# Low parts written over their weight chunks and a ring of eight; attention maps turned, scaled and summed in one matmul; other steps reordered

## The chip, the cores and the metric

The kernel runs on the 8 cores of one Trainium2 chip. The time is device microseconds of the slowest core for one launch. All arithmetic that counts is float32; products that must be exact to float32 are made from a high part and a low part of each operand in the format that the program calls `fp32r`.

## The reference, cut to what matters

One layer of a decoder serves a prompt of 512 tokens and 8 samples of 8 tokens. Two mixers share one input projection.

```
mod = silu(c) @ w_ada + b_ada;  shift, scale, gate = split(mod)
h = rmsnorm(x) * (1 + scale) + shift
u = h @ w_in      # q_a k_a v_a z_a | q_m k_m v_m o_m z_m | i_m f_m | g_a g_m
att = softmax(q1 k1 + alibi) v - lam * softmax(q2 k2 + alibi) v      # 8 heads, two maps each
hm  = mlstm(q_m, k_m, v_m, i_m, f_m)                                 # 4 heads
y_a = (rmsnorm_heads(att) * (1 - lam_init) * silu(z_a)) @ w_br_a
y_m = (sigmoid(o_m) * rmsnorm_heads(hm) * silu(z_m)) @ w_br_m
y = (sigmoid(g_a) * y_a + sigmoid(g_m) * y_m) @ w_out
out = x + gate * rmsnorm(y)       # also: keys, values and the mLSTM state
```

## The kernel before

Each core holds all 512 prompt tokens and its own sample as columns (T = 520) for the keys, and owns 64 prompt rows and 8 sample rows (NQ = 72) for everything else. Five programs, one per engine, are written out in order and meet by semaphores.

**The stream of weights.** Weights come as chunks of 128 x 1024 floats (512 KB). The list `STREAM` gives the order of the loads: modulation chunks ("ada", n) and weight chunks ("w", m). SyncE walks through it, waits until the slot of a load is free, and issues it; whatever stands behind a waiting load waits too. Up to the last tile the ring is `RAW` slots in `raw` and four in `wide_slots`; from the first own chunk on it is `raw` alone. A modulation chunk is used by TensorE as it is and frees its slot then (`ada_used`). A weight chunk is copied by ScalarE to a high part `w_hi` (`split_hi`), VectorE subtracts it to a low part `w_lo` (`split_lo`), and the slot is free at once (`lo_dve`), since TensorE reads only the two parts. ScalarE may overwrite `w_hi` of chunk m when TensorE has used chunk m (`used(m)`). Both splits run `AHEAD` = 3 chunks in front of TensorE; `SPLIT` = 4 places hold the parts.

**The stages.** (1) Squares of x on ScalarE, their sums on TensorE, `rinv`; 16 modulation chunks. (2) Key groups g = 0 to 7: in group g TensorE makes eight key tiles (`key_product`, 12 matmuls each) from weight chunks 2g (tiles 0 to 3) and 2g+1 (tiles 4 to 7), and between them the eight modulation chunks of block g+2, two behind every even tile. `mod_columns` turns a finished block, VectorE and ScalarE make the input h of the next group from it. (3) Tiles 8 to 13 (mLSTM keys, values), weight chunks 16 to 27, with the last 32 modulation chunks placed by `GATE_CH` as three, three and two behind each three chunks; `ada_rows` on ScalarE copies a finished block. (4) Own chunks s = 0 to 247, six matmuls each, in blocks of eight, with the side work placed by step numbers: gates (`S_GATES`, `S_ROWS`), stabiliser rows (`S_D`), weights of the state (`S_WK`), turned queries (`S_TQM`), four mLSTM heads (`S_MLS`, step 5), keys of the cache (`S_KT`), sample scores (`S_SC`), eight attention heads (`S_ATT`, step 7). In an attention head VectorE scales both maps of the head by their sums and `rinv_k`, TensorE turns them by four transposes (`weights_t`), VectorE adds the two and takes the low part (`am_lo`). (5) Steps 120 to 167 mix (`mixed_rows`, `mixed_values`). (6) The tail: sample outputs and state (`S_PV`), norms (`S_NORM`), turned products (`S_TP`), the branches `ym` and `ya`, the merge (`merged_t`) and `out`.

In a program each step s does its splits first (ahead of chunk s by `AHEAD`) and then the side work of that step, so a side operation on VectorE comes behind the split of its step.

Of the kernel before, what the change touches and what calls it, by code (L numbers as in the profile page):

```python
# [25 lines left out]
P = 128  # L26
# [46 lines left out]
GATE_CH = (3, 3, 2)  # L73
# [42 lines left out]
S_RS = S_ATT + ATT_STEP * HA + 3  # L116
S_XV = XV0
S_PV = XV0 + 3 * KT + 2
S_NORM = S_PV + 3
S_TP = S_NORM + 4  # L120
# [9 lines left out]
STREAM = [("ada", n) for n in range(4)] + [("w", 0)] + [("ada", n) for n in range(4, 2 * ADA_CH)] + [("w", 1)]  # L130
# [54 lines left out]
def build(nc):  # L185
# [34 lines left out]
    with ctx:  # L220

        regions = (("H", 2 * KT * T), ("KV", 16624), ("RAW", RAW * CHUNK), ("HI", SPLIT * CHUNK), ("LO", SPLIT * CHUNK),
# [27 lines left out]
        w_lo = sb("w_lo", "LO", [P, SPLIT, CHUNK], F32R)  # L250
# [13 lines left out]
        wide_slots = sb("wide_slots", "KV", [P, NT, CHUNK])  # L264
        at_m = at["KV"]
# [26 lines left out]
        sg_a = sb("sg_a", "KV", [NQ, D])  # L292
        vpage = sb("vpage", "KV", [P, PAGES, DATT], off=at_m)
# [9 lines left out]
        sq = sb("sq", "STAGE", [P, 2, T], off=0)  # L303
# [34 lines left out]
        kpage = sb("kpage", "H", [P, PAGES, DATT], off=at_mask)  # L338
# [24 lines left out]
        neg_half = sb("neg_half", "SMALL", [P, 8])  # L363

# [11 lines left out]
        m0c = sb("m0c", "SMALL", [NQ, HM])  # L376
# [3 lines left out]
        m0r = sb("m0r", "SMALL", [HM, 1])  # L380
# [5 lines left out]
        bif = sb("bif", "SMALL", [1, 8])  # L386
# [25 lines left out]
        def cc2(name, n_p=P):  # L412
# [12 lines left out]
        x_sq, ssq_ps, rinv_ready, xn_dve, xn_pool = sem("x_sq"), sem("ssq_ps"), sem("rinv_ready"), sem("xn_dve"), sem("xn_pool")  # L425
# [15 lines left out]
        ms_ps, p_ready, pt_ps, pt_hi, pt_lo, den_set = (  # L441
            sem("ms_ps"), sem("p_ready"), sem("pt_ps"), sem("pt_hi"), sem("pt_lo"), sem("den_set"))
# [56 lines left out]
        def _(sp):  # L499
# [34 lines left out]
        def _(pe):  # L534
# [28 lines left out]
            def kv_product(banks, kt, m, col, start, stop):  # L563
# [3 lines left out]
                for n, (w, h) in enumerate(((w_hi, h_hi), (w_hi, h_lo), (w_lo, h_hi))):  # L567
                    mm(a, w[:, m % SPLIT, c], h[:, kt, 0:HA_], start and n == 0, stop and n == 2)
                    done = mm(b, w[:, m % SPLIT, c], h[:, kt, HA_:T], start and n == 0, stop and n == 2)
# [11 lines left out]
            for kt in range(KT):  # L581
                pe.wait_ge(x_sq, kt + 1)
                mm(B6[:, 0:HA_], ones[:], sq[:, kt % 2, 0:HA_], kt == 0, kt == KT - 1)
                mm(B7[:, 0:HB_], ones[:], sq[:, kt % 2, HA_:T], kt == 0, kt == KT - 1).then_inc(ssq_ps, 1)
# [22 lines left out]
            for r in range(ADA_CH, 2 * ADA_CH):  # L607
                ada_chunk(r)
            for g in range(GROUPS):

                for t in range(KA_T):
                    key_product(g, t)
                    if g + 2 < ADA_SS and t % 2 == 0:
                        ada_chunk((g + 2) * ADA_CH + t)
                        ada_chunk((g + 2) * ADA_CH + t + 1)
                    if t == 1 and g + 1 < GROUPS:
                        mod_columns(g + 1)
# [38 lines left out]
            def own_chunk(s):  # L656
# [22 lines left out]
                for j in range(2):  # L679
# [32 lines left out]
            def mixed_values(kind, f):  # L712
# [10 lines left out]
                for h in heads:  # L723
# [4 lines left out]
                    mm(out, ax_hi[:, f % 2, at_h, :], w_lo[:, m % SPLIT, c], False, False)  # L728
# [10 lines left out]
            def gates_to_tokens():  # L739
# [3 lines left out]
                for i in range(NT + 1):  # L743
# [3 lines left out]
                    done = mm(out, ones[0:1, 0:n], bif[:], False, True)  # L747
# [81 lines left out]
            def mls_weights_t(hd):  # L829
# [91 lines left out]
            def weights_t(h):  # L921
# [7 lines left out]
                for i in range(NT):  # L929
                    done = nc.tensor.transpose(bank[4 + h % 2][:, i * P:(i + 1) * P], e_att[:, h % 2, i * P:(i + 1) * P], ident)  # L930
# [38 lines left out]
            for s in range(OWN_CH):  # L969
# [50 lines left out]
                for q in range(4):  # L1020
                    if s == after("ya", q) + 2:
# [13 lines left out]
        def _(act):  # L1035
# [20 lines left out]
            for kt in range(KT):  # L1056
# [915 lines left out]
```

## Time and profile before

| | |
|---|---|
| median of 3 runs | 798.76 us (798.48 to 802.17) |
| profiled execution | 795.07 us |
| its span, slowest core | 793.3 us (cores 787.3 to 793.3) |
| TensorE, VectorE, ScalarE busy | 90%, 68%, 50% of the span |
| moved by DMA | 203.39 MB, 256 GB/s on average |
| mean granted clock of the cores | 0.968 to 0.976 |

The span runs from the first to the last instruction of the slowest core. A group's mean is that of one instruction; matmuls overlap, so their means are longer than their distance.

### The profile page before, as it was taken

What the parts mean: (1) busy time and instruction counts of PE and PEld (TensorE: products, weight loads), DVE (VectorE), ACT (ScalarE), POOL (GpSimd) and SP (SyncE); (2) the same over time, 40 slices, a digit from 0 to 9 for tenths busy, and PEclk for the clock granted to TensorE, in tenths of its full rate; (3) what the DMA queues carried; (4) which work ended last, traced back from release to release, by engine and by line L of the source; (5) the groups of instructions that cost most, each with busy time, mean ns of one, the idle gap of its engine ahead of it and who ended that gap; (6) DMA issues with size and microseconds to landing.
All of it is one profiled execution on the core that took longest, in us unless ns stands there. A gap on an engine that the chain in (4) does not pass through costs nothing.

```text
span 793.3 us, 11264 instructions; the slowest of 8 cores (787.3 to 793.3 us)
## 1 busy us (share of the span) xinstructions
PE 712.0 (90%) x4369; PEld 505.8 (64%) x4369; DVE 537.2 (68%) x839; ACT 395.6 (50%) x569; POOL 68.8 (9%) x72
## 2 busy tenths in 40 slices
PE   5789999999989969899889888999999997978994
PEld 4247777897767854466455455569999744545662
DVE  0576766782111125899668999988999827888875
ACT  4432222412112135557556767667777625765772
POOL 0530000000000040110401000001212002000000
PEclk9999999999999979899999999999999998999998
DMA  8999999946658277578998899987777945999992
GB/s 261 338 331 312 309 315 330 317 128 226 218 191 255 86 247 226 196 245 272 311 295 279 276 279 292 310 272 220 217 231 232 267 164 173 291 329 303 289 324 98
DMA packets 56838, 203.39 MB, mean 256 GB/s; under 512 B 6824, under 2 KB 7080, under 8 KB 56072
## 3 DMA queue, kind: packets, MB, share of 16 engines
q1 hardware_dynamic: 55056, 195.92, 77.6%
q0 software_dynamic: 1728, 6.75, 2.7%
q8 instruction: 35, 0.57, 0.3%
q14 instruction: 19, 0.16, 0.1%
HBM read 200.86 MB, written 1.77 MB: 255 GB/s over the span
## 4 chain that ended last, share of the span: by engine, by line
PE 63%; DVE 16%; DMA 11%; ACT 5%; issue 3%; POOL 0%; SPq 0%; POOLq 0%; ACTq 0%
PE bank L536 60%; DVE w_lo L1284 9%; DMA raw<-w_own 5%; ACT w_hi L1039 3%; DMA raw<-w_kv 2%; DMA wide_slots<-w_ada 1%; DMA raw<-w_ada 1%; DMA x_n<-x_t 1%; DVE e_att L1646 1%; PE bank L560 1%; DMA wide_slots<-w_kv 1%; PE bank L930 1%; DVE mxs L1641 1%; DVE e_att L1638 1%; ACT junk L1039 0%
## 5 line engine op out<-in xcount | busy, mean ns | idle before, releaser
L1284 DVE TENSOR_TENSOR w_lo<-raw,w_hi 128x1024 fp32r<-128x1024 f32 (+1 forms) x269 | 318.1, 1203 | 116.8 <-ACT w_hi L1039 115.9
L1039 ACT ACTIVATE w_hi<-raw 128x1024 fp32r<-128x1024 f32 (+1 forms) x269 | 275.6, 1031 | 231.2 <-PE bank L536 123.4
L536 PE MATMUL bank<-w_hi,own_hi 128*72 128x512 f32 x272 | 117.9, 434 | 8.3 <-DVE w_lo L1284 7.5
L536 PE MATMUL bank<-w_hi,own_lo 128*72 128x512 f32 x272 | 111.1, 408 | 0.0
L536 PE MATMUL bank<-w_lo,own_hi 128*72 128x512 f32 x272 | 110.9, 408 | 0.0
L536 PE MATMUL bank<-h_hi,w_hi 128*128 128x256 f32 x448 | 94.6, 292 | 0.2 <-DVE h_lo L1330 0.2
L536 PE MATMUL bank<-h_lo,w_hi 128*128 128x256 f32 x448 | 90.2, 283 | 0.0
L536 PE MATMUL bank<-h_hi,w_lo 128*128 128x256 f32 x448 | 90.0, 282 | 0.0
L536 PEld LDWEIGHTS bank<-h_hi,w_hi 128*128 128x128 f32 x448 | 68.9, 188 | 31.1 <-DVE ka_t L1352 15.9
L536 PEld LDWEIGHTS bank<-h_hi,w_lo 128*128 128x128 f32 x448 | 69.4, 188 | 0.0
L536 PEld LDWEIGHTS bank<-h_lo,w_hi 128*128 128x128 f32 x448 | 69.4, 188 | 0.0
L536 PEld LDWEIGHTS bank<-w_hi,own_hi 128*72 128x72 f32 x272 | 40.2, 148 | 37.6 <-DVE w_lo L1284 9.5
L1352 DVE TENSOR_TENSOR ka_t<-ka_t,bank 128x256 f32<-128x256 f32 x112 | 42.4, 421 | 31.0 <-PE bank L536 30.3
L536 PEld LDWEIGHTS bank<-w_lo,own_hi 128*72 128x72 f32 x272 | 40.2, 148 | 26.4 <-issue 3.6
L536 PEld LDWEIGHTS bank<-w_hi,own_lo 128*72 128x72 f32 x272 | 40.4, 148 | 24.0 <-issue 4.8
L536 PE MATMUL bank<-w_hi,ax_hi 128*72 128x128 f32 (+1 forms) x192 | 42.9, 245 | 1.5 <-issue 0.9
L536 PE MATMUL bank<-w_lo,ax_hi 128*72 128x128 f32 (+1 forms) x192 | 43.3, 245 | 0.0
L536 PE MATMUL bank<-w_hi,ax_lo 128*72 128x128 f32 (+1 forms) x192 | 43.3, 245 | 0.0
L536 PE MATMUL bank<-raw,cpad 128*32 128x512 f32 x220 | 37.0, 626 | 4.1 <-DMA raw<-w_ada 3.9
L1039 ACT ACTIVATE h_hi<-x_n,mod,s 128x512 fp32r<-128x512 f32 (+1 forms) x32 | 16.7, 593 | 46.4 <-DVE s L1317 46.4
L1813 POOL TENSOR_TENSOR tmp<-own_hi,own_lo 128x96 f32<-128x96 f32 x16 | 19.4, 1213 | 168.8 <-DVE ax_lo L1670 168.8
L536 PE MATMUL bank<-wide_slots,cpad 128*32 128x512 f32 x164 | 28.1, 603 | 2.4 <-DMA wide_slots<-w_ada 2.1
(309 smaller groups left out, 986.6 us busy)
## 6 DMA issues: line engine op xcount, KB each, us to landing
raw<-w_own SPq DMA_DIRECT2D x232, 512.0 KB, 5.7
raw<-w_ada SPq DMA_DIRECT2D x55, 512.0 KB, 7.7
wide_slots<-w_ada SPq DMA_DIRECT2D x41, 512.0 KB, 11.8
raw<-w_kv SPq DMA_DIRECT2D x21, 512.0 KB, 5.8
x_n<-x_t SPq DMA_DIRECT2D x4, 1040.0 KB, 11.0
raw<-x_tok SPq DMA_DIRECT2D x16, 256.0 KB, 5.2
wide_slots<-w_kv SPq DMA_DIRECT2D x7, 512.0 KB, 5.6
mask<-mask POOLq DMA_DIRECT2D x1, 1480.0 KB, 9.0
```

The lines of the kernel that those rows point to most:

```text
L536: return nc.tensor.matmul(out, lhsT, rhs, start=start, stop=stop, skip_group_check=True)
L560: done = nc.tensor.transpose(B5[:, j * P:(j + 1) * P], rows[:, j * P:(j + 1) * P], ident)
L930: done = nc.tensor.transpose(bank[4 + h % 2][:, i * P:(i + 1) * P], e_att[:, h % 2, i * P:(i + 1) * P], ident)
L1039: return nc.scalar.activation(out, in_, func, **kw)
L1284: V.tensor_tensor(w_lo[:, m % SPLIT, 0:n], raw_of("w", m)[0][:, 0:n], w_hi[:, m % SPLIT, 0:n], ALU.subtract).then_inc(lo_dve, 1)
L1352: done = V.tensor_tensor(ka_t[:, t, cols], ka_t[:, t, cols], part, ALU.add)
L1638: V.scalar_tensor_tensor(e_att[:, r, 0:TP], cc2("distm"), -SLOPE[h] * DH ** 0.5, bank[6 + r][:], ALU.mult, ALU.add).then_inc(sc_used, 1)
L1641: link(V.tensor_reduce(mxs[:, r:r + 1], e_att[:, r, 0:TP], AX.X, ALU.max))
L1646: V.scalar_tensor_tensor(e_att[:, r, 0:TP], e_att[:, r, 0:TP], coef[:, r:r + 1], rinv_k[:], ALU.mult, ALU.mult).then_inc(comb_set, 1)
L1813: G.tensor_tensor(tmp[:, f % 2, :, OWN:NQ], *parts, ALU.add).then_inc(samp_set, 1)
```

## The change

The low part is written over the raw chunk (`raw_lo`, `wide_lo`), so there is no `w_lo`. Its room goes into slots: `RAW` is 8, `SPLIT` 6, `AHEAD` 5. SyncE waits for `used(j)` of a weight chunk where it waited for `lo_dve`.

```
-RAW = 6
-SPLIT = 4
+RAW = 8
+SPLIT = 6
-AHEAD = 3
+AHEAD = 5
-GATE_CH = (3, 3, 2)
+GATE_CH = (4, 4, 0)
-S_SMALL, S_GATES, S_ROWS, S_D = 0, 1, 5, 8
+S_GATES, S_ROWS, S_D = 1, 5, 9
-S_TQM = S_WK + 3
+S_TQM = S_WK + 5
-S_MLS, MLS_STEP = S_TQM + 2, 5
+S_MLS, MLS_STEP = S_TQM + 2, 4
-S_TQA = STATE_AT + 2
-S_KT = S_TQA + 9
+S_TQA = STATE_AT + 1
+S_KT = S_TQA + 2
-S_ATT, ATT_STEP = S_SC + 3, 7
+S_ATT, ATT_STEP = S_SC + 3, 8
-S_NORM = S_PV + 3
+S_NORM = S_PV + 1
...
-        if _g + 2 < ADA_SS:
+        if _g == 0:
+            STREAM += [("ada", ADA_CH + 2 * _t), ("ada", ADA_CH + 2 * _t + 1)]
+            if _t == 1:
+                STREAM.append(("w", 1))
+        elif _g + 2 < ADA_SS:
             STREAM.append(("ada", (_g + 2) * ADA_CH + _t))
-        if _g + 1 < GROUPS and _t % 4 == 1:
-            STREAM.append(("w", 2 * _g + 2 + _t // 4))
+        if _g + 1 < GROUPS and _t in ((3, 7) if _g else (5, 7)):
+            STREAM.append(("w", 2 * _g + 2 + (_t == 7)))
...
-                    sp.wait_ge(ada_used if was == "ada" else lo_dve, j + 1)
+                    sp.wait_ge(*((ada_used, j + 1) if was == "ada" else used(j)))
```

Group 0 of the keys starts after one modulation block and holds the next two (16 chunks). TensorE:

```
                     key_product(g, t)
-                    if g + 2 < ADA_SS and t % 2 == 0:
+                    if g == 0:
+                        ada_chunk(ADA_CH + 2 * t)
+                        ada_chunk(ADA_CH + 2 * t + 1)
+                    elif g + 2 < ADA_SS and t % 2 == 0:
                         ada_chunk((g + 2) * ADA_CH + t)
                         ada_chunk((g + 2) * ADA_CH + t + 1)
```

The squares of x are taken by ScalarE and VectorE, two tiles each of four, and added, so TensorE sums 8 tiles and not 16. GpSimd's small loads (`m0c`, `m0r`, `bif`, `prow`, `pages`) are issued at the very start, and its products of x with `rinv` wait for `h_lo_made` >= 2. `kpage` has room of its own and is gathered right behind the state's load; `vpage` is gathered where both were. `ada_rows` is one chunk earlier in stage 3.

The maps are no longer scaled by VectorE before they are turned. A selection of 128 x 64, scaled by the row's coefficient, is the moving side of the matmul that turns them, and `rinv` of each key (a column, `rinv_c`, made once) is applied behind it:

```
-                        V.scalar_tensor_tensor(e_att[:, r, 0:TP], e_att[:, r, 0:TP], coef[:, r:r + 1], rinv_k[:], ALU.mult,
-                                               ALU.mult).then_inc(comb_set, 1)
+                        V.tensor_scalar(comb_p[:, r, :], cc2("sel_p"), coef[:, r:r + 1], None, ALU.mult).then_inc(comb_set, 1)
...
-                        maps = bank[4 + r][:].rearrange("p (i c q) -> p i q c", i=NT, c=2)
-                        V.tensor_reduce(a_w[:, r, :].rearrange("p (i q) -> p i q", i=NT), maps, AX.X, ALU.add).then_inc(at_set, 1)
+                        V.tensor_tensor(a_w[:, r, :].rearrange("p (i q) -> p i q", i=NT),
+                                        bank[4 + r][:, 0:NT * OWN].rearrange("p (i q) -> p i q", i=NT), bc(rinv_c[:], OWN),
+                                        ALU.mult).then_inc(at_set, 1)
...
-                    done = nc.tensor.transpose(bank[4 + h % 2][:, i * P:(i + 1) * P], e_att[:, h % 2, i * P:(i + 1) * P], ident)
+                    done = mm(bank[4 + h % 2][:, i * OWN:(i + 1) * OWN], e_att[:, h % 2, i * P:(i + 1) * P], comb_p[:, h % 2, :])
```

High and low part of a head's map are one instruction each where they were four. The mLSTM heads drop their scaling by `rinv_k` and get `mls_scaled` instead. In the tail the norm of the mLSTM heads is computed, rooted and applied apart from that of attention (steps 171 to 175 where it was 173 and 174), and the merge's turn is one step later.

Where the loads wait, in the order of SyncE's program. Before, in the middle of the key groups; `lo_dve` is the low part that VectorE has written, `ada_used` a modulation chunk that TensorE has used:

```order
L518 DMA raw<-w_kv 128x1024 [waits lo_dve]
L516 DMA raw<-w_ada 128x1024 [waits ada_used] x4
L518 DMA raw<-w_kv 128x1024 [waits lo_dve]
L516 DMA wide_slots<-w_ada 128x1024 [waits ada_used] x4
L518 DMA raw<-w_kv 128x1024 [waits lo_dve]
```

After, at the same place; `ka_ps` counts key tiles that TensorE has finished:

```order
L533 DMA wide_slots<-w_ada 128x1024 [waits ka_ps]
L533 DMA wide_slots<-w_ada 128x1024 [waits ada_used]
L533 DMA raw<-w_ada 128x1024 [waits ada_used]
L535 DMA raw<-w_kv 128x1024 [waits ada_used]
L533 DMA raw<-w_ada 128x1024 [waits ada_used]
L533 DMA raw<-w_ada 128x1024 [waits ka_ps]
```

The load that waited for a weight chunk was a weight chunk again, for the group after the next; now it is a modulation chunk, and it waits for tiles. On TensorE, tile 4 of group 1 in the changed kernel and what stands behind it (`raw_ready10` is the slot that w2 leaves, `lo_dve` the low part of w3):

```order
L553 MATMUL bank<-h_hi,w_hi 128x256 [waits ka_sum,lo_dve]
L553 MATMUL bank<-h_hi,w_hi 128x264
...
L553 MATMUL bank<-h_hi,raw_lo 128x264
L553 MATMUL bank<-wide_slots,cpad 32x512 [waits raw_ready9]
L553 MATMUL bank<-wide_slots,cpad 32x512
L553 MATMUL bank<-wide_slots,cpad 32x512 [waits raw_ready10]
L553 MATMUL bank<-wide_slots,cpad 32x512
```

Tile 3 of group 1, just ahead of these rows, is the last that reads w2; one tile and one modulation chunk (ada 28) stand between it and ada 29.

VectorE in one attention head, before:

```order
L1508 TENSOR_TENSOR coef<-coef,sgn 128x1 [waits dve_chain]
L1646 SCALAR_TENSOR_TENSOR e_att<-e_att,coef,rinv_k 128x512 [waits dve_chain]
L1284 TENSOR_TENSOR w_lo<-raw,w_hi 128x1024 [waits hi_ready] x2
L1652 TENSOR_REDUCE a_w<-bank 128x256 [waits at_ps]
L1284 TENSOR_TENSOR w_lo<-raw,w_hi 128x1024 [waits hi_ready]
L1656 TENSOR_TENSOR am_lo<-a_w,am_hi 128x2x32 [waits am_hi_set]
L1656 TENSOR_TENSOR am_lo<-a_w,am_hi 128x2x32 x3
```

and in the changed kernel:

```order
L1536 TENSOR_TENSOR coef<-coef,sgn 128x1 [waits dve_chain]
L1675 TENSOR_SCALAR comb_p<-c_95,coef 128x64 [waits dve_chain]
L1302 TENSOR_TENSOR raw_lo<-raw,w_hi 128x1024 [waits hi_ready] x2
L1679 TENSOR_TENSOR a_w<-bank,rinv_c 128x256 [waits at_ps]
L1302 TENSOR_TENSOR raw_lo<-raw,w_hi 128x1024 [waits hi_ready]
L1684 TENSOR_TENSOR am_lo<-a_w,am_hi 128x8x32 [waits am_hi_set]
```

The product over 512 columns is a scaled selection of 64, the sum of maps a product over 256, and four subtractions are one.

## Rows read from the trace of the kernel before

**Rows 1.** The page: the span, and TensorE's busy time, share and instructions.

```profile
span 793.3 us, 11264 instructions; the slowest of 8 cores (787.3 to 793.3 us)
PE 712.0 (90%) x4369; PEld 505.8 (64%) x4369; DVE 537.2 (68%) x839; ACT 395.6 (50%) x569; POOL 68.8 (9%) x72
```

**Rows 2.** Busy time by stage; last: granted clock, DMA share, GB/s.

```profile
67.00:84.00 17.00, 17.00 (x136) 13.09 (x135) 11.57 (x28) 4.70 (x7) 0.00 (x0) 1.00 1.00 308
151.00:162.50 11.50, 11.50 (x98) 11.50 (x97) 9.32 (x25) 4.94 (x7) 1.59 (x2) 1.00 0.93 330
285.00:321.00 36.00, 28.16 (x123) 17.08 (x123) 15.99 (x31) 13.44 (x17) 5.62 (x10) 0.79 0.71 233
321.00:350.00 29.00, 24.84 (x117) 15.02 (x116) 25.67 (x52) 16.99 (x28) 5.77 (x4) 0.90 0.60 189
350.00:392.00 42.00, 40.99 (x197) 25.35 (x197) 36.90 (x61) 28.21 (x46) 8.27 (x7) 1.00 0.94 292
392.00:413.00 21.00, 14.71 (x62) 8.76 (x60) 11.14 (x12) 11.81 (x13) 0.00 (x0) 0.92 0.99 304
413.00:534.00 121.00, 109.76 (x476) 66.64 (x477) 111.24 (x172) 81.80 (x127) 2.06 (x3) 1.00 0.91 285
676.00:738.00 62.00, 51.92 (x221) 29.92 (x222) 52.18 (x58) 40.14 (x44) 0.00 (x0) 0.97 0.94 304
738.00:783.00 45.00, 45.00 (x215) 28.77 (x212) 34.00 (x30) 31.49 (x38) 0.00 (x0) 1.00 0.84 274
```

The columns behind the length are TensorE, its weight loads, VectorE, ScalarE and GpSimd.

**Rows 3.** SyncE's timeline in the key groups: start, length, load issued.

```profile
80.45 0.33 SPq L518 DMA_DIRECT2D raw<-w_kv  x1
97.19 0.33 SPq L518 DMA_DIRECT2D raw<-w_kv  x1
```

**Rows 4.** Line 518's loads issued from 181 to 250 us.

```profile
L518 SPq DMA_DIRECT2D raw<-w_kv x6: 327/328/328, 181.3 to 249.7; - x6
...
DMA to landing us min/median/max: 3.6/5.1/7.3
```

**Rows 5.** Waits, 150 to 285 us: total, times, longest.

```profile
PE bank L560 <- ACT rows L1039: 5.2, 3, 3.0
```

**Rows 6.** Stretches behind and in a gap, columns as in rows 2.

```profile
231.00:235.00 4.00, 4.00 (x17) 0.96 (x16) 0.48 (x1) 0.26 (x1) 0.00 (x0) 0.57 0.02 6
...
285.00:291.00 6.00, 0.04 (x1) 0.00 (x0) 1.86 (x3) 1.06 (x1) 1.54 (x3) 0.84 0.98 333
291.00:299.00 8.00, 7.91 (x30) 6.07 (x31) 0.93 (x6) 2.87 (x4) 4.08 (x7) 0.50 0.52 174
```

**Rows 7.** Timeline of VectorE and ScalarE around group 0: start, length.

```profile
28.83 5.80 DVE L1299 TENSOR_TENSOR x_n<-x_n,rinv 128x520 f32<-128x520 f32 x4 [8.99 <-ACT rinv L1039]
...
35.15 0.60 ACT L1039 ACTIVATE rows<-bank 128x512 f32<-128x512 f32 x1 [5.47 <-PE bank L536]
...
61.69 0.70 DVE L1330 TENSOR_TENSOR h_lo<-h_tmp,h_hi 128x520 fp32r<-128x520 f32 x1
...
68.52 0.76 DVE L1352 TENSOR_TENSOR ka_t<-ka_t,bank 128x256 f32<-128x256 f32 x2 [0.67 <-PE bank L536]
```

**Rows 8.** The page's loads: count, KB each, median us to landing.

```profile
mask<-mask POOLq DMA_DIRECT2D x1, 1480.0 KB, 9.0
```

**Rows 9.** TensorE's waits over the span: total, times, longest.

```profile
PE bank L940 <- DVE hm L1688: 5.5, 1, 5.5
...
PE bank L794 <- DVE qsm L1592: 3.7, 1, 3.7
```

**Rows 10.** VectorE's groups, 410 to 535 us: busy us, mean ns, idle before.

```profile
L1646 DVE SCALAR_TENSOR_TENSOR e_att<-e_att,coef,rinv_k 128x512 f32<-128x512 f32 x8 | 6.0, 751 | 0.3
...
L1652 DVE TENSOR_REDUCE a_w<-bank 128x256 f32<-128x512 f32 x8 | 5.5, 684 | 0.0
...
L1631 DVE TENSOR_SCALAR comb<-c,coef 128x64 f32<-128x64 f32 x1 | 0.3, 254 | 0.0
```

**Rows 11.** The page's groups, same columns.

```profile
L1352 DVE TENSOR_TENSOR ka_t<-ka_t,bank 128x256 f32<-128x256 f32 x112 | 42.4, 421 | 31.0 <-PE bank L536 30.3
```

More of the change, by code:

```diff
@@ L477, in pair, with lo_of @@
             return (B2, B3) if hd % 2 == 0 else (B6, B7)
+        def lo_of(m):
+            slot = SLOT[AT_STREAM[("w", m)]]
+            return raw_lo[:, slot] if slot < RAW else wide_lo[:, slot - RAW, :]
         def raw_of(kind, i):
@@ L580, in _ @@
             pe.wait_ge(ones_set, 1)
[L581 to L584, printed above, removed]
+            for j in range(KT // 2):
+                pe.wait_ge(sq_sum, j // 2 + 1)
+                mm(B6[:, 0:HA_], ones[:], sq[:, j, 0:HA_], j == 0, j == KT // 2 - 1)
+                mm(B7[:, 0:HB_], ones[:], sq[:, j, HA_:T], j == 0, j == KT // 2 - 1).then_inc(ssq_ps, 1)
             def key_product(g, t):
@@ L746, in gates_to_tokens @@
                     mm(out, gfi[:, i * P:i * P + n], cc1("ifsel")[0:16, :], True, False)
-                    done = mm(out, ones[0:1, 0:n], bif[:], False, True)
+                    mm(out, ones[0:1, 0:n], bif[:], False, True)
+                pe.wait_ge(kept_set, 1)
+                for i in range(NT):
+                    done = mm(B4[:, 200 + i:201 + i], rinv_k[0:1, i * P:(i + 1) * P], ones[0:1, 0:1])
                 done.then_inc(gate_ps, 1)
@@ L1020, in _ @@
                 for q in range(4):
-                    if s == after("ya", q) + 2:
+                    if s == after("ya", q) + 3:
                         merged_t(q)
@@ L1255, in _ @@
                 for q in range(4):
-                    if s == after("ya", q) + 2:
+                    if s == after("ya", q) + 3:
                         act.wait_ge(yt_ps, q + 1)
@@ L1293, in _ @@
             V.tensor_scalar(cpad[:, :, 0:2], c_th[:], 0.5, None, ALU.mult).then_inc(c_d, 1)
+            for n in range(4):
+                d = sq_d[:, 2 * n:2 * n + 2, :]
+                dve.wait_ge(x_in[n], 16)
+                link(V.tensor_tensor(d, x_n[:, 4 * n + 2:4 * n + 4, :], x_n[:, 4 * n + 2:4 * n + 4, :], ALU.mult))
+                dve.wait_ge(x_sq, n + 1)
+                V.tensor_tensor(sq[:, 2 * n:2 * n + 2, :], sq[:, 2 * n:2 * n + 2, :], d, ALU.add).then_inc(sq_sum, 1)
             dve.wait_ge(in_vec, 16)
@@ L1708, in _ @@
                 for q in range(4):
-                    if s == after("ya", q) + 3:
+                    if s == after("ya", q) + 4:
                         for j in range(2):
@@ L1736, in link @@
                 pool.wait_ge(pool_chain, chain[0])
+            link(G.memset(m0c[:], 0.0))
+            pool.dma_start(m0c[OWN:NQ, :], m0_row.to_broadcast([TS, HM])).then_inc(in_m0, 16)
+            pool.dma_start(m0r[:], m0_col).then_inc(in_m0, 16)
+            pool.dma_start(bif[:], b_if).then_inc(in_m0, 16)
+            pool.dma_start(prow_sb[:], prow).then_inc(in_page, 16)
+            pool.dma_start(page_b[:], pages.to_broadcast([P, PAGES])).then_inc(in_page, 16)
+            pool.wait_ge(in_page, 32)
+            link(G.tensor_scalar(idx[:], page_b[:], P, None, ALU.mult))
+            link(G.tensor_tensor(idx[:], idx[:], prow_sb[:].to_broadcast([P, PAGES]), ALU.add))
             pool.wait_ge(rinv_ready, 1)
@@ L1777, in _ @@
             pool.wait_ge(ktok_out, 16)
+            pool.wait_ge(ada_used, ADA_BLOCKS * ADA_CH)
+            for pg in range(PAGES):
+                pool.indirect_dma_start(kpage[:, pg, :], None, cache_k, bass.IndirectOffsetOnAxis(ap=idx[:, pg:pg + 1], axis=0)).then_inc(in_kpage, 16)
             G.memset(qbd[:], 0.0).then_inc(zeroed, 1)
@@ L1871, in consts @@
     put("sdist", np.where(sd >= 0, sd, -NEG))
+    put("sel_p", np.tile(np.eye(OWN), (2, 1)))
     sel = np.zeros((P, OWN))
```

162 lines of the change are left out of this document (79 added, 83 removed).

## The prediction

> **What bounds the kernel now.** I read the page first. The span is 793.3 us and the profiled execution took 795.07 us; the median of the three runs shown is 798.76 us, 3.7 us above it, so I work out a difference against the profiled execution and add it to the median. TensorE is busy 712.0 us, 90% of the span [rows 1]. So the time is TensorE's own work plus 81 us of gaps, start and end with them, plus what it loses at half clock. The split into stages says which other engine causes a gap [rows 2]. In the key groups TensorE is full (17.0 of 17 us) and the DMA engines are nearly full as well, 308 GB/s at a share of 1.00. From 285 to 350 us TensorE waits, and its granted clock is 0.79 and 0.90 on average. From 350 to 534 us VectorE is as full as TensorE (36.9 of 42 us, 111.2 of 121 us) and the DMA share is 0.91 to 0.99. Three resources are near their limits there. The last stage, 32 chunks of `out` in 45.0 us, shows what a chunk costs TensorE when nothing is late: 1.4 us.
>
> **The rule for slots, and what it does to the key groups.** Before, a weight chunk's slot in `raw` is free as soon as VectorE has written its low part elsewhere. Now the low part stands in the slot, so it is free only when TensorE has used the chunk. SyncE's loads are issued in order, so everything behind waits too. What matters is the distance between that release and the first use of what comes into the slot. The ring has 12 places and the key groups consume 10 loads each. The modulation chunk that follows w2 in its slot is ada 29. w2 is released after tile 3 of group 1. TensorE then does tile 4, ada 28, and wants ada 29: the order rows show it. From 151 us on eight tiles take 11.5 us, so a tile costs 1.44 us [rows 2]. A group with modulation chunks takes 97.19 − 80.45 = 16.74 us [rows 3], so a modulation chunk costs (16.74 − 0.5 − 11.5) / 8 = 0.59 us, with 0.5 us for the group's transposes. The load has 1.44 + 0.59 = 2.0 us. The nearest rows for its landing are the nine first-of-a-burst loads between 181 and 250 us, with the DMA engines idle before most: 3.6 us at least, 5.1 us median, 7.3 us at most [rows 4]. TensorE stands still for 5.1 − 2.0 = 3.1 us. The pattern comes back every half group, from ada 29 to ada 61: nine times, 9 × 3.1 = 28 us.
>
> A gap of 3 us has a price behind it. Where TensorE waited 3.0 us [rows 5], the four microseconds after had a mean granted clock of 0.57, most of them the lower level, 1.2 instead of 2.4 GHz: 4 × 0.43 = 1.7 us lost [rows 6]. I count 1.7 us behind seven of nine, since two of the nine landings (3.6 and 3.9 us) would leave a gap under 2 us: 12 us. Together **+40 us**; bounds: landing 3.6 us and no clock loss, 9 × 1.6 = 14 us; landing 7.3 us, 9 × (5.3 + 1.7) = 63 us.
>
> The Trainium skill (DMA: Bandwidth & Descriptors, Anatomy of one DMA) fits one transfer as 2.0 us plus its bytes at 436 GB/s, for the GpSimd path. For 524,288 bytes that is an estimate of 3.2 us, and nine waits of 1.2 us would be 11 us. The rows above have no landing as short as that.
>
> **The first group.** SyncE's twelve first loads need no wait, the squares are shared by ScalarE and VectorE, and GpSimd begins its products later, so VectorE's steps before group 0 should not take double time (its four products of 128x520 with `rinv` took 5.80 us beside GpSimd's, a subtraction of that size alone 0.70 us [rows 7]). Eight modulation chunks (4.7 us) leave the stretch between the first `rows` at 35.15 us [rows 7] and group 0. I put the start of group 0 at 39 us instead of 47. It now holds 16 modulation chunks: 8 × 1.44 + 16 × 0.59 + 0.6 = 21.6 us, to 60.6 us. There ada 22 waits for w1's slot, released by tile 7 just ahead of it: no time at all to hide 5.1 us, 1.7 us of clock, 1.2 us for the last pair, and about 1.5 us since nine loads share one burst: 70 us, where group 1 began at 67: its first sum stands at 68.52, a tile later [rows 7]. **+3 us** (−4 to +6).
>
> **Tiles after the keys.** Here the four-by-four placing gives every load more than two chunks of time and `rows` is copied one chunk earlier, in front of the late load. TensorE's waits for ScalarE's `rows` were 5.2 us [rows 5], one of them with the 1.7 us behind it: **−7 us** (−4 to −8).
>
> **Own chunks up to the mixing stage.** Term by term. The small loads for the gates move from GpSimd's late stretch to the very start: the 6.0 us gap goes, and with it half of the 8.0 us at clock 0.50 behind it [rows 6], −10 us. At the start they are a few KB on GpSimd's queue, ahead of work that waits for `rinv` anyway. But GpSimd's queue then issues mask, constants, state and two key pages within a few us (4.1 MB by their shapes, with two small ones ahead); the mask took 9.0 us to land [rows 8] and the gate rows come some 9 us after it now, so 0 to 2 us come back. The queries' turn moves from two chunks behind VectorE's product to four: its 3.7 us wait [rows 9] and 1.7 us of clock go, −5 us. Key pages leave the full DMA stretch 392 to 413 us, where TensorE was busy 14.7 of 21 us; value pages stay: −3 us. In the attention stretch VectorE sets the pace. Per head it drops a 751 ns product for a selection of the kind that takes 254 ns, and a 684 ns reduction [rows 10] for a product of 128x256, 421 ns by the nearest row [rows 11]; four small subtractions become one: 0.8 to 1.0 us, −7 us over eight heads. The mLSTM heads lose one product and gain another, in a stretch that is also full on TensorE and DMA: nothing. Turning maps with `comb_p` has the four matmuls that the transposes were; the sum of two maps comes free in it. Sum **−25 us**. Bounds: TensorE is busy 28.2 + 24.8 + 41.0 + 14.7 + 109.8 = 218.5 us between 285 and 534, of which the clock took 36 × 0.21 + 29 × 0.10 + 21 × 0.08 = 12 us [rows 2]; 206 of 249 us are left, and as some gap stays, −38 is the best. The other bound is −8. It is reached if five chunks ahead do not help: the ring holds 8 chunks in all where 6 raw and 3 split ones stood before, and 112 chunks plus 5 MB at the 304 GB/s of the full stretch from 392 us [rows 2] need 210 us.
>
> **Mixing stage and tail.** The mixing stage is TensorE's own and keeps its time. In the tail the norms start two chunks earlier and GpSimd's first root no longer waits for the second sums, so six chunks cover what four did: the 5.5 us wait [rows 9] and about 3 us at half clock go. The merge's turn comes one chunk later; its waits are inside the stretch from 676 us with a DMA share of 0.94 [rows 2], which takes most of that back. **−9 us** (−4 to −14).
>
> **Sum.** 40 + 3 − 7 − 25 − 9 = +2 us, so 798.76 + 2 = **801 us**: large gains and a large new wait that cancel.
>
> **Rivals.**
> A, the forecast, chance 0.45: between 790 and 814 us by the ends I believe most (waits 32 to 48, own part −20 to −32).
> B, faster, 0.20: TensorE does not fall to half clock behind the new waits. For it: a gap just under 3 us is near the shortest that showed it. Place: the nine restarts in groups 1 to 5; price 12 us; it decides once the loads land within about 4.3 us. Then the gap is 2.3 us at most, 9 × 2.3 = 21 instead of 40: 782 us. By the Trainium skill's fit (DMA: Bandwidth & Descriptors, Anatomy of one DMA) it would be 11 instead of 40, 772 us, for which I hold 0.04 of these 0.20.
> C, faster, 0.13: the own part reaches TensorE's floor, −38 instead of −25: 788 us. For it: three stalls there begin with something late on one engine only. Against: VectorE and DMA would both run at 95% or more.
> D, slower, 0.17: the shorter ring and the DMA rate hold the own part, −8 instead of −25: 818 us. For it: a share of 0.91 to 0.99 from 350 us on.
> E, slower, 0.05: five loads at once land later, 7.3 us each: 63 instead of 40, 824 us.
>
> **The numbers.** About 0.5%, 4 us, is what a measurement of this kernel can tell from no change. Of A's 0.45, 0.08 lies under 795, 0.19 within, 0.18 over 803. With B and C that makes faster 0.38 (some of each lands within); within 0.21; slower, with D and E, 0.41. The range from 777 to 824 holds B to E but for their outer ends; A's own range is 790 to 814.
>
> **What the profile of the changed kernel would show.** In groups 1 to 5, nine waits of TensorE for a `w_ada` load of about 3 us, the clock at 0.50 behind most, a DMA share that falls from 0.95 to about 0.7, and a group that takes 25 us instead of 16.7. Group 1 starting near 70 us, with one wait of 5 us just ahead. No wait for `rows` between 210 and 310 us. No gap ahead of the gates. VectorE's work per attention head shorter by 0.8 us or more. No wait for `hm` over 1 us. I am wrong if the nine waits are under 2 us, or if the stretch from the first own chunk to the mixing stage does not take 215 to 235 us.

## The result and the profile after

The changed kernel took 846.75 us (median of 4 runs, 844.87 to 852.44) against 798.62 us for the kernel before: ratio 1.0615, 95% interval 1.0542 to 1.0688. That is 48 us slower. The forecast was +2 us, in a range up to 824 us. In some executions of every version the cores of one die show a lower granted clock and take longer; the medians and ratios below leave these out, which leaves e4 two executions and no ratio, and e6 three.

The page of the changed kernel (columns as in [rows 1]):

```profile
span 843.1 us, 11198 instructions; the slowest of 8 cores (824.4 to 843.1 us)
PE 737.9 (88%) x4377; PEld 519.5 (62%) x4377; DVE 529.5 (63%) x812; ACT 386.0 (46%) x521; POOL 66.0 (8%) x72
```

TensorE is busy 26 us more than in [rows 1], with nearly the same number of instructions. It does the same work at a lower clock: the mean granted clock of this core is 0.936, that of the slowest core before was 0.971. It also waits 24 us more. To see where, I cut both spans at the end of own chunk 1, own chunk 120 and the first chunk behind the mixing stage (slowest core; TensorE's timeline gives the ends):

| us | up to chunk 1 | own part, 1 to 120 | mixing | tail | span |
|---|---|---|---|---|---|
| before | 285.0 | 248.9 | 95.7 | 163.7 | 793.3 |
| changed | 314.2 | 265.5 | 98.8 | 164.6 | 843.1 |
| difference | +29.2 | +16.6 | +3.1 | +0.9 | +49.8 |
| forecast | +36 | −25 | 0 | −9 | +2 |

Chunks are counted from 1. By the medians of the eight cores the differences are +28.4, +13.5, +4.6 and −4.1 us, so the tail is shorter on most cores and longer on two, the slowest among them. The first column was forecast in the right direction and 7 us too high. The own part went the other way, and that is the error.

**The key groups.** Stretches of the changed kernel, columns as in [rows 2]:

```profile
88.00:112.00 24.00, 19.17 (x134) 13.18 (x132) 13.41 (x32) 4.70 (x7) 0.00 (x0) 1.00 0.63 235
112.00:136.00 24.00, 20.33 (x132) 14.60 (x132) 11.46 (x28) 4.70 (x7) 0.00 (x0) 0.93 0.63 226
136.00:160.00 24.00, 20.88 (x136) 14.73 (x136) 11.89 (x28) 4.70 (x7) 0.00 (x0) 0.93 0.63 232
160.00:184.00 24.00, 20.01 (x134) 14.67 (x132) 11.98 (x28) 4.58 (x7) 0.00 (x0) 0.93 0.61 219
```

A group takes about 24 us instead of 16.7 (groups 1 to 5 take 116.9 us on this core and took 83.6 before), and the DMA share is 0.63 instead of 1.00. TensorE's nine waits for `w_ada` here are 1.4 to 2.2 us long, and half clock stands behind the four longest. SyncE and TensorE around tile 4 of a group (start, length, idle time before):

```profile
107.91 1.28 SPq L533 DMA_DIRECT2D wide_slots<-w_ada  x3
109.23 0.85 SPq L535 DMA_DIRECT2D wide_slots<-w_kv  x1
```

```profile
109.26 1.05 PE L553 MATMUL bank<-raw,cpad 128*32 128x512 f32 x4
112.40 1.05 PE L553 MATMUL bank<-wide_slots,cpad 128*32 128x512 f32 x4 [2.09 <-DMA wide_slots<-w_ada]
```

SyncE is released by the tile at 107.91. TensorE asks for the load behind that release at 110.3 and has it at 112.4, 4.5 us after the issue; I had put 5.1. The Trainium skill's fit (DMA: Bandwidth & Descriptors, Anatomy of one DMA), which is for the GpSimd path, would be 3.2 us, an estimate; the measurement decides. The loads then come in bursts. The DMA line from 84 to 181 us, 40 slices of 2.4 us:

```profile
DMA  0899019960499504994079920599319990699303
GB/s 0 236 414 422 15 17 383 412 269 0 78 372 421 213 5 93 383 414 191 0 157 414 417 103 3 140 387 409 145 19 316 372 368 17 108 399 424 150 0 42
```

Two slices above 360 GB/s each time, then next to nothing until the next tile is finished.

**The own part.** Chunk 1 to chunk 120, before and changed:

```profile
285.05:533.90 248.85, 218.33 (x968) 132.75 (x969) 200.80 (x325) 152.25 (x228) 21.67 (x24) 0.95 0.86 269
```

```profile
314.24:579.71 265.47, 232.14 (x1009) 142.60 (x1009) 192.76 (x288) 148.97 (x191) 16.69 (x17) 0.92 0.76 249
```

VectorE and ScalarE have less to do and the stretch is longer: the amount of their work is not the bound. The DMA share fell from 0.86 to 0.76. By the medians of the cores the changed kernel is still 2 us ahead at chunk 60 (138.1 us from chunk 1, 140.3 before) and loses 16 us in the sixty chunks behind it, which hold most of the attention heads. Waits of the changed kernel from 430 to 580 us, the attention heads (total, times, longest):

```profile
ACT w_hi L1060 <- DMA raw<-w_own: 38.5, 46, 2.2
DVE raw_lo L1302 <- ACT w_hi L1060: 36.5, 39, 3.2
...
ACT w_hi L1060 <- PE bank L553: 26.2, 16, 4.7
...
PE bank L553 <- DVE comb_p L1675: 18.2, 8, 3.0
```

The same wait of TensorE in the eight heads before (413 to 534 us), where it waited for the scaled maps:

```profile
PE bank L930 <- DVE e_att L1646: 10.9, 8, 2.3
```

Before, ScalarE waited for loads here for 1.9 us in all; now it is 38.5. The chain of waits shows how that reaches TensorE (start, length, what):

```profile
443.16 7.55 PE bank L553 x34
450.71 0.02 issue
450.73 5.52 DMA raw<-w_own
456.25 0.02 issue
456.27 1.06 ACT w_hi L1060
457.34 0.02 issue
457.36 1.22 DVE raw_lo L1302
458.59 0.09 DVE coef L1535
458.67 0.02 issue
458.69 0.17 DVE coef L1536
458.87 0.02 issue
458.89 0.27 DVE comb_p L1675
459.16 0.04 issue
459.20 4.56 PE bank L553 x14
463.76 0.02 issue
463.77 4.69 DMA raw<-w_own
```

This is a closed loop. TensorE uses a chunk and frees its slot, the load takes 5.5 us, the two splits 2.3 us, then VectorE comes to the selection that stands behind that split, and TensorE has waited for it:

```profile
459.20 1.12 PE L553 MATMUL bank<-comb_p,e_att 128*128 128x64 f32 x4 [2.95 <-DVE comb_p L1675]
```

It goes round once in each head, and five of the eight gaps have half clock behind them. TensorE does not wait here for the low part of a weight chunk: eight slots give a load 8 × 1.39 = 11.1 us up to TensorE's own use, and load and splits take 7.8. All of the 18.2 us is waiting for the selection, which VectorE takes up only behind the split that runs ahead. The load is late for that split, and the order of VectorE's program hands the delay on.

### The profile page after: what moved, and what is told of

The parts are those of the page before. It is cut to its first block, busy times and chain, and to the rows that moved or that the text cites. A ratio compares the mean times of both kernels' runs of the same rounds, so it can differ in the third digit from the quotient of the medians.

```text
span 843.1 us, 11198 instructions; the slowest of 8 cores (824.4 to 843.1 us)
## 1 busy us (share of the span) xinstructions
PE 737.9 (88%) x4377; PEld 519.5 (62%) x4377; DVE 529.5 (63%) x812; ACT 386.0 (46%) x521; POOL 66.0 (8%) x72
## 4 chain that ended last, share of the span: by engine, by line
PE 60%; DMA 21%; DVE 9%; ACT 4%; issue 3%; SPq 2%; POOLq 0%; ACTq 0%; POOL 0%; DVEq 0%
PE bank L553 59%; DMA raw<-w_own 12%; DVE raw_lo L1302 5%; DMA raw<-w_ada 5%; ACT w_hi L1060 3%; DMA wide_slots<-w_kv 2%; DMA wide_slots<-w_ada 2%; SPq L533 2%; PE bank L577 1%; DVE o_tmp L1752 0%; DVE o_tmp L1753 0%; SPq L520 0%; ACT e_att L1060 0%; DVE km_sel L1474 0%; DVE comb_p L1675 0%
## 5 line engine op out<-in xcount | busy, mean ns | idle before, releaser
L1302 DVE TENSOR_TENSOR raw_lo<-raw,w_hi 128x1024 fp32r<-128x1024 f32 (+1 forms) x268 | 316.8, 1197 | 159.8 <-ACT w_hi L1060 158.4
L553 PE MATMUL bank<-raw_lo,own_hi 128*72 128x512 f32 x272 | 113.4, 417 | 0.0
L553 PE MATMUL bank<-h_hi,w_hi 128*128 128x256 f32 x448 | 97.9, 301 | 2.7 <-DVE h_lo L1354 2.7
L553 PE MATMUL bank<-h_lo,w_hi 128*128 128x256 f32 x448 | 93.3, 291 | 0.0
L553 PEld LDWEIGHTS bank<-h_hi,w_hi 128*128 128x128 f32 x448 | 72.0, 196 | 33.9 <-issue 24.7
L553 PEld LDWEIGHTS bank<-h_lo,w_hi 128*128 128x128 f32 x448 | 72.7, 197 | 0.0
L553 PE MATMUL bank<-h_hi,raw_lo 128*128 128x256 f32 x320 | 66.0, 288 | 0.0
L553 PE MATMUL bank<-raw,cpad 128*32 128x512 f32 x256 | 49.1, 633 | 16.4 <-DMA raw<-w_ada 16.4
L553 PEld LDWEIGHTS bank<-raw_lo,own_hi 128*72 128x72 f32 x272 | 41.1, 151 | 27.1 <-issue 5.1
L553 PEld LDWEIGHTS bank<-h_hi,raw_lo 128*128 128x128 f32 x320 | 51.4, 195 | 0.0
L553 PE MATMUL bank<-raw_lo,ax_hi 128*72 128x128 f32 (+1 forms) x192 | 43.3, 245 | 0.0
L1060 ACT ACTIVATE h_hi<-x_n,mod,s 128x512 fp32r<-128x512 f32 (+1 forms) x32 | 16.7, 593 | 54.3 <-DVE s L1341 54.3
## 6 DMA issues: line engine op xcount, KB each, us to landing
mask<-mask POOLq DMA_DIRECT2D x1, 1480.0 KB, 10.9
```

Source lines behind the costliest of these rows:

```text
L553: return nc.tensor.matmul(out, lhsT, rhs, start=start, stop=stop, skip_group_check=True)
L1060: return nc.scalar.activation(out, in_, func, **kw)
L1302: V.tensor_tensor(lo_of(m)[:, 0:n], raw_of("w", m)[0][:, 0:n], w_hi[:, m % SPLIT, 0:n], ALU.subtract).then_inc(lo_dve, 1)
```

## The experiments

**Theory 1:** what counts is the lead of a load. Its slot is free when chunk n − RAW is used, and its split stands AHEAD chunks in front of TensorE, so it has RAW − AHEAD chunks of 1.39 us to land. I call this the lead. Before it was 6, since VectorE freed the slot. The change made it 8 − 5 = 3, 4.2 us, and a load takes 5.4 us (the page's median over all own loads; 5.0 us in the heads, and 6.1 us in those of e5, where the DMA engines are fuller). **Theory 2:** the new steps of the side work cost the time, whatever the ring does. **Theory 3:** not the lead but AHEAD itself, since VectorE's side work stands behind later splits.

### e1 to e4: the ring, the storage and the key groups

e1: `-AHEAD = 5`, `+AHEAD = 3`, and with it the last tile's output step behind the loop, as in every kernel below with AHEAD 3. 

> The changed kernel with AHEAD 3 where it had 5 (RAW 8 and SPLIT 6 stay; the last tile then needs its output step behind the loop). Theory 1: a slot is free when TensorE has used the chunk, and the split of a load stands AHEAD chunks in front of TensorE, so only RAW - AHEAD = 3 loads can be on their way; with AHEAD 3 it is 5. The own part (first own chunk to the mixing stage, 265 us now) falls to 230 to 245 us, DMA share there from 0.75 to about 0.9, and the total to 815 to 830 us; the nine waits in the key groups stay. Theory 2: the new steps of the side work (selection of the maps behind three splits, heads eight chunks apart, keys of the cache) cost the time whatever the ring does: own part over 258 us, total over 840.

e2: `+RAW = 10`, `+SPLIT = 4`, `+AHEAD = 3`. 

> The same memory cut otherwise: RAW 10, SPLIT 4, AHEAD 3, low part in its slot as in the changed kernel. Theory 1: seven loads on their way, so the own part falls to 220 to 235 us, and as the ring of the key groups has 14 places, every load there has two tiles more time and the nine waits go (about 25 us with the clock behind them): 770 to 795 us. Theory 2: only the key groups gain, own part over 258 us, 815 to 825 us. If AHEAD itself and not the number of loads on their way is the cause, the own part equals that of the run with RAW 8 and AHEAD 3.

e3:

```
-RAW, SPLIT, AHEAD = 8, 6, 5
+RAW, SPLIT, AHEAD = 6, 4, 3
...
-                    sp.wait_ge(*((ada_used, j + 1) if was == "ada" else used(j)))
+                    sp.wait_ge(ada_used if was == "ada" else lo_dve, j + 1)
...
-            return raw_lo[:, slot] if slot < RAW else wide_lo[:, slot - RAW, :]
+            return w_lo[:, m % SPLIT]
```

> The changed kernel with the storage of before: low parts in w_lo, RAW 6, SPLIT 4, AHEAD 3, a slot free when VectorE has made the low part. All other edits (head, maps, steps, tail) stay, so this is the other edits alone. Theory 1: own part 225 to 240 us, no waits for modulation loads in the key groups, 775 to 795 us, faster than before. Theory 2: own part over 255 us, 810 to 825 us, slower than before.

e4:

```
-SLOT = [n % (RAW + NT) if n < WIDE else (n - WIDE) % RAW for n in range(len(STREAM))]
+SLOT = [(RAW + i % NT if k == "w" else i % RAW) if n < WIDE else (n - WIDE) % RAW for n, (k, i) in enumerate(STREAM)]
```

> The changed kernel with one edit: up to the last tile, weight chunks go round the four wide slots and modulation chunks round the eight raw ones, same order of loads. No load then waits for a tile just ahead of its use. Both theories: the nine waits of TensorE between 88 and 184 us (16 us of waiting, five to six half-clock spells of 1.5 us behind them) and the 4.6 us wait at 66 us with its 2.5 us of half clock go, the own part stays at 262 to 268 us: total 815 to 825 us. Rival: the loads are short of DMA time there anyway and the waits come back elsewhere, total over 838 us.

| | median us | ratio to before (95%) | up to chunk 1 | own part |
|---|---|---|---|---|
| e1, RAW 8, AHEAD 3 | 790.96 | 0.9963 (0.9935 to 0.9991) | 313.3 | 230.3 |
| e2, RAW 10, AHEAD 3 | 764.06 | 0.9606 (0.9584 to 0.9629) | 284.8 | 235.0 |
| e3, storage of before | 762.26 | 0.9582 (0.9553 to 0.9612) | 273.0 | 237.7 |
| e4, two rings | 802.85 (799.34 and 806.36) | none | 270.7 | 267.4 |

The last two columns are of the slowest core of the profiled execution. By its two executions e4 is worth some 44 us and not the 22 to 32 I had expected. With one number changed, e1 takes 35 us out of the own part and leaves the key groups as they are. Theory 2 is out. The totals of e1, e2 and e3 are 24, 6 and 13 us below the ranges I had given: I had not counted the tail, which falls too, from 164.6 us to 151.9, 149.4 and 154.2. e1 and e4 each remove one of two independent losses. Together they should be worth 56 + 44 = 100 us, and e5 below, which has both edits, is worth 94. e3 removes both losses as well, and e2 all but some 9 us ahead of chunk 1 (281.0 against 272.4 us by the medians of the cores). e3 also shows that all other edits together are a gain of 4%, and that the loss lies in the storage, its slots and AHEAD.

### e5 to e8: the lead against AHEAD

All four have the two rings of e4 and differ in RAW, SPLIT and AHEAD: e5 is 8, 6, 3; e6 is 6, 6, 3; e7 is 10, 4, 3; e8 is 8, 6, 4.

> Two rings up to the last tile as in the run before, RAW 8, SPLIT 6, AHEAD 3: a load has 5 chunks of TensorE's time between the release of its slot and its split. Theory 1 (this lead, RAW - AHEAD, sets the own part): 228 to 234 us from chunk 1 to chunk 120, as with the common ring of 12, and total 745 to 755 us, 791 less the 40 us that the two rings gave. Theory 3 (AHEAD alone sets it, by where VectorE's side work stands behind the splits) expects the same.

> As e5, but RAW 6: AHEAD stays 3 and the lead is 3 chunks, as in the changed kernel (8 - 5). Theory 1: the own part is as slow as in the changed kernel, 258 to 272 us, with a DMA share near 0.75, and the total 790 to 815 us. Theory 3: the own part is that of e5, 228 to 236 us, total 745 to 758 us. Between 240 and 255 us both have a share.

> As e5, but RAW 10 and SPLIT 4: lead 7, AHEAD 3, the memory of the changed kernel. With a common ring of 14 this was 764 us; two rings take the 4.5 us wait for the modulation rows at 67 us away: 750 to 760 us. Theory 1 expects nothing more of a lead of 7 than of 5 once the DMA engines are full (own part 230 to 236 us); if the lead were still short at 5, 225 us.

> As e5, but AHEAD 4 (RAW 8, SPLIT 6): lead 4. Theory 1: between lead 5 and lead 3, own part 238 to 255 us, total 758 to 785 us. Theory 3: also between AHEAD 3 and 5. With e6 it tells how steep the loss is.

| lead | AHEAD | kernel | median us | ratio (95%) | own part, median of the cores (range) |
|---|---|---|---|---|---|
| 3 | 5 | e4 | see above | | 263.6 (256.6 to 269.5) |
| 3 | 3 | e6 | 820.53 | 1.0322 (1.0258 to 1.0386) | 256.8 (252.3 to 270.5) |
| 4 | 4 | e8 | 774.43 | 0.9762 (0.9706 to 0.9818) | 241.1 (237.1 to 247.2) |
| 5 | 3 | e5 | 752.64 | 0.9476 (0.9427 to 0.9525) | 228.8 (225.9 to 231.6) |
| 7 | 3 | e7 | 755.65 | 0.9509 (0.9463 to 0.9556) | 233.3 (232.1 to 235.0) |

(The profile of e6 is of its longest execution, 835.29 us, but the median span of its cores there, 807.5 us, lies among those of the three executions counted, 804.9 to 808.9.) With the lead held at 3, AHEAD 5 against 3 moves the own part by 7 us. With AHEAD held at 3, lead 3 against 5 moves it by 28 us. RAW differs in both pairs in turn, and it cannot be the cause by itself either: e4 and e5 both have RAW 8 and are 35 us apart. So theory 1 carries the loss and theory 3 at most a quarter. The loss is steep: 28, 12, 0 us at leads of 3, 4, 5 (4 with AHEAD 4), which are 4.2, 5.6 and 7.0 us of TensorE's time against loads of 5.0 to 6.1 us. e6's total is above what theory 1 gave (815 was the end), because its ring of six costs time ahead of chunk 1 too (281.6 against 272.5 us) and its tail is 23 us longer than that of e5 (172.6 against 149.3, medians of the cores); why the tail is longer than in e4 (156.2), which has the same lead, stays open.

e7 has a larger lead and is no better. It also has SPLIT 4 instead of 6, and its waits from 380 to 511 us tell which of the two its splits meet:

```profile
ACT w_hi L1060 <- PE bank L553: 40.2, 51, 3.9
```

ScalarE never waits for a load there, only for TensorE to give back a place in `w_hi`. So the places are what holds e7's splits, 4 − 3 = 1 chunk ahead of TensorE, and e2 and e3, also with SPLIT 4, have nearly the same own part (234.7 us both by the medians of the cores; e1, with SPLIT 6, has 229.0). The changed kernel has 6 − 5 = 1 as well and 26.2 us of that wait, so the 7 us between e4 and e6 may be the same thing. No run changes SPLIT alone; that it costs these 4.5 us is not shown.

The own part and the attention waits of e5, as shown above for the changed kernel (waits from 380 to 506 us):

```profile
273.76:505.31 231.55, 217.79 (x1008) 134.75 (x1009) 192.56 (x290) 149.21 (x193) 15.84 (x17) 0.97 0.90 286
```

```profile
ACT w_hi L1060 <- DMA raw<-w_own: 30.3, 46, 2.9
...
DVE raw_lo L1303 <- ACT w_hi L1060: 13.6, 18, 2.9
...
PE bank L553 <- DVE comb_p L1676: 3.0, 3, 1.6
```

ScalarE still waits for loads, but VectorE much less, and of TensorE's waits for the selection 3.0 us are left of 18.2. Of the 33.9 us between this and the changed kernel 14.3 are TensorE busy longer (clock 0.92 against 0.97) and 19.6 are waiting.

### e9 to e11: three terms of the sum, each alone on the kernel before

e9 moves GpSimd's small loads to the start:

```
+            pool.dma_start(m0c[OWN:NQ, :], m0_row.to_broadcast([TS, HM])).then_inc(in_m0, 16)
+            pool.dma_start(bif[:], b_if).then_inc(in_m0, 16)
...
             pool.wait_ge(rinv_ready, 1)
```

> The kernel before with one part of the change: GpSimd issues m0c, m0r, bif, prow and pages at the very start and not behind the last modulation block. Prediction's term: the 6.0 us gap ahead of the gates and half of the 8 us at half clock behind it go, 10 us, of which 0 to 2 come back: 786 to 791 us. Rival: the mask, issued right behind, is what the gates' rows then wait for, and the gap only moves: within 3 us of before.

e10 takes the attention maps' edit alone:

```
-                        V.scalar_tensor_tensor(e_att[:, r, 0:TP], e_att[:, r, 0:TP], coef[:, r:r + 1], rinv_k[:], ALU.mult,
-                                               ALU.mult).then_inc(comb_set, 1)
+                        V.tensor_scalar(comb_p[:, r, :], cc2("sel_p"), coef[:, r:r + 1], None, ALU.mult).then_inc(comb_set, 1)
...
-                    done = nc.tensor.transpose(bank[4 + h % 2][:, i * P:(i + 1) * P], e_att[:, h % 2, i * P:(i + 1) * P], ident)
+                    done = mm(bank[4 + h % 2][:, i * OWN:(i + 1) * OWN], e_att[:, h % 2, i * P:(i + 1) * P], comb_p[:, h % 2, :])
```

> The kernel before with one part of the change: the eight attention heads scale a selection of 64 columns instead of the map and turn with it, one instruction each for the high and the low part; heads stay seven chunks apart, mLSTM heads as before. Prediction's term: 0.8 to 1.0 us of VectorE less per head in a stretch where VectorE sets the pace, -7 us: 787 to 790 us. Rival: TensorE and DMA hold the stretch anyway, under 2 us.

e11 takes the norms and the merge's step alone:

```
-S_NORM = S_PV + 3
-S_TP = S_NORM + 4
+S_NORM = S_PV + 1
+S_TP = S_NORM + 6
...
-                    if s == after("ya", q) + 2:
+                    if s == after("ya", q) + 3:
                         merged_t(q)
```

> The kernel before with one part of the change: norms two chunks earlier and in two parts, the merge's turn one chunk later. Prediction's term: the 5.5 us wait for hm and 3 us of half clock go, -9 us (-4 to -14): 785 to 790 us. Rival: the two parts wait elsewhere in the tail, within 3 us of before.

e9 took 793.85 us, ratio 0.9981 (0.9959 to 1.0003). The 6.04 us gap right behind chunk 1 is gone, and one as long stands behind chunk 5, ahead of the products with the mask:

```profile
297.63 2.72 PE L536 MATMUL bank<-mask,nlf 128*4 128x256 f32 x6 [6.05 <-issue]
```

```profile
mask<-mask POOLq DMA_DIRECT2D x1, 1480.0 KB, 16.8
c<-const POOLq DMA_DIRECT2D x1, 684.0 KB, 20.1
c_s<-state_c POOLq DMA_DIRECT2D x1, 514.0 KB, 23.2
```

The mask was issued 13 us earlier than before and landed 16.8 us after its issue instead of the 9.0 of [rows 8]; the rival held. e10 took 794.93 us, ratio 0.9999 (0.9976 to 1.0022): nothing. In the same heads (420.6 us to chunk 120; compare the before row of the same stretch, shown first):

```profile
420.93:533.90 112.97, 101.73 (x442) 60.74 (x441) 105.36 (x165) 78.39 (x123) 2.06 (x3) 1.00 0.90 283
```

```profile
420.59:534.33 113.74, 106.88 (x474) 65.37 (x473) 97.85 (x141) 76.92 (x99) 2.05 (x3) 0.98 0.90 285
```

VectorE is busy 7.5 us less, as the term said, and the stretch is no shorter. TensorE's wait for VectorE in the heads did get shorter, from the 10.9 us shown above to

```profile
PE bank L542 <- DVE comb_p L1654: 6.7, 8, 1.6
```

and the same 4.2 us are found on every core. It is not the whole 7.5, since VectorE's wait for `w_hi` grew from 6.5 to 14.8 us. But TensorE got 5.1 us busier. Part of that is the clock (0.98), and most is the product itself, turned maps before and in e10:

```profile
430.85 0.66 PE L930 MATMUL bank<-c,e_att 128*128 128x128 f32 x4 [1.36 <-DVE e_att L1646]
```

```profile
430.02 1.10 PE L542 MATMUL bank<-comb_p,e_att 128*128 128x64 f32 x8 [0.89 <-DVE comb_p L1654]
```

Over eight heads the turning takes 8.8 us on every core where it took 5.2 on this one (5.2 to 5.7 on the eight). So 4.2 us of waiting were bought with 3.6 us of TensorE's time.

e11 took 786.6 us, ratio 0.9889 (0.9859 to 0.9919), 8.8 us of 795.4. The term was 9.

### e12: one more step moved in the fastest kernel

e12 is e5 with `S_TQA = STATE_AT + 3` where it was `+ 1`. 

> The fastest kernel so far (two rings, RAW 8, SPLIT 6, AHEAD 3: 752.6 us) with S_TQA two steps later, so that TensorE turns the attention queries when VectorE has the denominators. The 2.6 us wait at 360 us goes; it has no half-clock spell behind it, and the steps behind move by two chunks: 749 to 753 us. If the wait comes back at another turn: 752 to 755 us.

It took 757.21 us, not the 749 to 753 I had expected. The 2.6 us wait is gone from its trace, but the ratio, 0.9502 (0.9465 to 0.9539), lies within the interval of e5: no effect on the total can be told. **e5 is the fastest kernel found**, 752.64 us, 5.2% under the kernel before and 11% under the changed one, by one line for the rings and one number (with the output step that goes with it).

## Why the prediction was wrong, by its own steps

**The slots in the key groups, +40 us: the mechanism right, the size too high.** Groups 1 to 5 lost 33 us on the slowest core and 30 by the medians of the cores, inside the bounds of 14 to 63. A half group lost 3.7 us and not 4.4, the waits were 1.4 to 2.2 us and not 3.1, and half clock stood behind four of the nine, not seven. Seven of the nine are under the 2 us that the prediction named as a sign of being wrong.

**The first group, +3 us: it came out at +8 (+6 by the medians).** It began at 40.0 us, near the 39 forecast, but a 2.7 us wait for `h_lo` ahead of it left a granted clock of 0.80 over its first 13 us, and it took 26.4 us to the late load and not 21.6. TensorE waited 4.6 us for that load (5.1 forecast), with five microseconds at half clock behind it. Two rings (e4) remove this wait together with the nine others: 43.5 us up to chunk 1 on the slowest cores, 38.6 by the medians (311.6 to 273.0).

**Tiles after the keys, −7 us: right by the medians.** From the start of group 6 to chunk 1 it is 122.3 us where it was 129.5 (−7.2; −12.2 on the slowest core), and no wait for `rows` is left.

**The own part, −25 us: the step that failed.** It came out at +16.6 us, 41.6 us off on the slowest core (38.5 by the medians), most of the whole miss. By e3 some 28 us of that is the storage (262.8 against 234.7 us) and some 10 us the terms inside the −25. The prediction wrote down the rule itself (a slot is free only when TensorE has used the chunk, and what matters is the distance from there), and applied it to the key groups alone. For the own part it asked only whether the DMA engines could deliver so many bytes in the time, and set a bound of −8 us (case D) that its own 210 us did not give: against 249 us that sum would allow −39. The bytes were not the limit; the share fell to 0.76. The stretch took 265.5 us, outside the 215 to 235 that the prediction had set as its other sign. The distance from release to split, 3 chunks of 1.39 us against loads of 5.4 us, was two lines of arithmetic away, and so was the order of VectorE's program, in which the selection stands behind that split. Case D named the shorter ring but not this mechanism or its size.

**The terms inside the −25.** With the storage of before the other edits gave 14.6 us in the own part (medians 249.3 and 234.7, e3): 1.2 us up to chunk 40 and 13.4 behind it. Small loads, 10 forecast: alone they gave 1.5 us (0 to 3.3 by the interval of e9), since TensorE then waited for the mask. In the changed kernel there is no gap ahead of the gates and none ahead of the mask's products, and chunks 1 to 5 take 10.3 us where they took 17.3 (medians); how much of that was left at chunk 120, with the steps behind it moved, no run shows. Attention on VectorE, 7 forecast: none found with heads seven chunks apart (e10). VectorE did hold TensorE up in the heads, and the wait fell by 4.2 us; the mis-sized step is the turning, which was taken to cost what the transposes cost and takes 3.6 us more. The turned queries, the key pages and heads eight chunks apart were not tried alone. The 3.7 us wait of the queries is not in e3's or e5's trace; waits of 2.3 us for a low part and 2.6 to 3.2 us for the denominators stand there instead, so it went in part to the next thing late.

**Mixing, 0: 3.1 us too low.** The lead of 3 holds there too: the kernels with a lead of 3 take 97.7 to 99.9 us on their slowest cores, those with 4 or more 95.3 to 95.7, as before.

**Tail, −9: right alone (e11), not in the changed kernel (+0.9).** The wait for `hm` is gone there as well. By the medians the stage is 4.1 us shorter. But on two of the eight cores, the slowest among them, a longer wait (1.97 and 2.55 us) leaves TensorE at half clock at the start of the samples' outputs, and it stays there through them:

```profile
690.00:700.00 10.00, 10.00 (x28) 1.64 (x25) 0.00 (x0) 0.00 (x0) 0.00 (x0) 0.50 0.00 0
```

From chunk 121 to 123 this is 26.2 us where it was 17.1 before and 14.8 in e5. The six other cores waited 0.7 to 1.4 us there and took 15.6 to 16.4 us. The time of a kernel is that of its slowest core, so two such cores are enough.

## What to carry to other kernels

When a buffer is freed later, write down for every stage how long a load has between the release of its slot and the first instruction that needs it, and set that against the landing time. Where other work stands in order behind the first consumer (here VectorE's side work behind the split), it is the distance to that consumer that counts, so looking further ahead with the same number of slots shortens it. Bytes per second don't show this, and neither do busy shares: a full-looking VectorE got 7.5 us lighter and the kernel no faster, as the work had gone to TensorE. Not tried: side work put ahead of the split, with AHEAD left at 5.

## What was unexpected

- Four transposes of 128x128 are four records and 0.66 us; four products of 128x64 with a selection scaled by numbers are eight records and 1.10 us at the same clock. Half the columns cost more time.
- A gap of 2.0 us at 680 us is followed by the clock at 0.50 from 684 to some 706 us in the changed kernel; in the key groups a gap of 2.09 us is followed by some 3.5 us at half clock and one of 1.76 by none. At the same place in e8 one core took 17.1 us behind a gap of 2.16 us and another 27.7 us behind one of 2.22.
- The step from a lead of 4 to 3 chunks costs 16 to 23 us. Of the 34 us between e5 and the changed kernel in the own part TensorE is busy for 14, at a clock of 0.92 against 0.97.
